# A decoder block on one core: x handed over transposed as well, gain vectors as columns, mixer weights packed by chunk, and a new order of the first transfers

**Profiler page.** The page is one execution under the profiler, slowest core; times in us unless marked ns, Lnnn a source line. Parts: engine busy times, 40 slices in busy tenths (PEclk is TensorE's granted clock), DMA queues, the critical chain, the costliest instruction groups (busy, mean ns, idle before and its releaser), DMA issues.

```text
span 1221.4 us, 12440 instructions
## 1 busy us (share of the span) xinstructions
PE 1143.5 (94%) x5360; PEld 588.4 (48%) x5361; DVE 392.4 (32%) x619; ACT 202.4 (17%) x273; POOL 8.4 (1%) x19
## 2 busy tenths in 40 slices
PE   7999999999999999989898988989999779989887
PEld 6788888874344343424342434343443344343336
DVE  6964765641132121303030403131302121221226
ACT  6464545430000010101010101010100000000115
POOL 0000010000000000000000000000000000000000
PEclk9999999999999999999999999999999989999999
DMA  9855345898999999999999999999999999999990
GB/s 346 317 173 170 114 168 206 357 427 367 399 420 427 428 428 428 428 429 428 427 427 428 428 423 428 428 427 427 427 428 428 429 425 427 427 429 425 421 372 35
DMA packets 57500, 457.25 MB, mean 374 GB/s; under 512 B 5466, under 2 KB 6874, under 8 KB 30370
## 3 DMA queue, kind: packets, MB, share of 16 engines
q1 hardware_dynamic: 55632, 453.26, 89.7%
q10 hardware_dynamic: 1810, 3.14, 0.8%
HBM read 455.34 MB, written 1.05 MB: 374 GB/s over the span
## 4 chain that ended last, share of the span: by engine, by line
PE 62%; DMA 33%; DVE 3%; issue 1%; ACT 0%; SPq 0%; DVEq 0%; ACTq 0%; POOLq 0%; POOL 0%
PE ps L674 61%; DMA ring<-in_w_down 27%; DMA ring<-in_w_gate_up 5%; DVE w_split L1481 1%; PE ps L681 1%; PE ps L982 0%; DMA const<-in_const 0%; PE ps L999 0%; DVE over_xn L1489 0%; SPq L627 0%; DVE ring L1773 0%; DVE ring L1536 0%; DVE B L1719 0%; DVE B L1723 0%; DVE B L1720 0%
## 5 line engine op out<-in xcount | busy, mean ns | idle before, releaser
L674 PE MATMUL ps<-ring,B 128*64 128x512 f32 (+1 forms) x2976 | 659.4, 597 | 50.3 <-DMA ring<-in_w_gate_up 34.2
L674 PEld LDWEIGHTS ps<-ring,B 128*64 128x64 f32 (+1 forms) x2976 | 226.7, 140 | 468.3 <-issue 463.7
L1719 DVE TENSOR_SCALAR B<-ps 128x1024 f32<-128x1024 f32 x16 | 19.6, 1225 | 462.1 <-PE ps L982 379.7
L674 PE MATMUL ps<-w_split,over_BhT 128*128 128x512 f32 x480 | 152.3, 393 | 0.9 <-DVE ring L1540 0.8
L1481 DVE TENSOR_TENSOR w_split<-ring,w_split 128x1024 fp32r<-128x1024 f32 x87 | 104.7, 1223 | 67.8 <-ACT w_split L1224 67.3
L1224 ACT CAST w_split<-ring 128x1024 fp32r<-128x1024 f32 x87 | 90.4, 1052 | 101.6 <-PE ps L674 99.0
L674 PE MATMUL ps<-w_split,over_xn 128*128 128x512 f32 x256 | 100.0, 390 | 0.0
L674 PEld LDWEIGHTS ps<-w_split,over_BhT 128*128 128x128 f32 x480 | 90.0, 189 | 19.9 <-DVE ring L1540 1.2
L1350 ACT COPY B<-ps 128x512 f32<-128x512 f32 x28 | 15.0, 588 | 508.4 <-PE ps L982 508.4
L674 PE MATMUL ps<-const,xn 128*128 128x128 f32 x512 | 61.6, 279 | 4.1 <-DVE const L1688 3.6
L674 PEld LDWEIGHTS ps<-const,xn 128*128 128x128 f32 x512 | 60.0, 196 | 6.8 <-issue 6.8
(11 more groups left out here) (166 smaller groups left out, 495.4 us busy)
## 6 DMA issues: line engine op xcount, KB each, us to landing
ring<-in_w_gate_up SPq DMA_DIRECT2D x118, 2048.0 KB, 32.4
ring<-in_w_down SPq DMA_DIRECT2D x56, 2048.0 KB, 31.8
ring<-in_w_in SPq DMA_DIRECT2D x28, 1024.0 KB, 5.4
ring<-in_w_gate_up SPq DMA_DIRECT2D x18, 1024.0 KB, 11.5
ring<-in_w_down SPq DMA_DIRECT2D x16, 1024.0 KB, 25.5
ring<-in_w_branch SPq DMA_DIRECT2D x8, 1024.0 KB, 6.9
ring<-in_w_out SPq DMA_DIRECT2D x4, 1024.0 KB, 5.0
ring<-in_w_ple_gate SPq DMA_DIRECT2D x4, 1024.0 KB, 19.9
```

What stands on the lines that cost most here:

```text
L674: return pe.matmul(out, lhsT, rhs, start=start, stop=stop, skip_group_check=True)
L1719: step(ve.tensor_scalar(gate, two_banks(0), LIMIT, None, ALU.min))
```

**Timings so far.**

| | us |
|---|---|
| median of 3 runs | 1223.81 (1223.16 to 1223.88) |
| span of the profiled execution, first to last instruction | 1221.4 |
| TensorE busy | 1143.5 (94% of the span) |
| VectorE busy | 392.4 (32%) |
| ScalarE busy | 202.4 (17%) |
| moved by DMA | 457.25 MB, mean 374 GB/s |

**Computes.**

```python
h = rms_norm(x, g_mix_norm[i])
proj = h @ w_in[i]                       # 1024 -> 7168 columns, 14 blocks of 512
q, k, v, g_ret, u_pool, gate_a, gate_b = jnp.split(proj, ...)
qh = rotary(q.reshape(B, S, RET_HEADS, RET_HEAD_DIM), positions)
kh = rotary(k.reshape(B, S, RET_HEADS, RET_HEAD_DIM), positions) * (RET_HEAD_DIM ** -0.5)
...
merged = jax.nn.sigmoid(gate_a) * branch_a + jax.nn.sigmoid(gate_b) * branch_b
x = x + merged @ w_out[i]
h2 = rms_norm(x, g_ffn_norm[i])
x = x + moe(h2, w_router[i], b_router[i], w_gate_up[i], b_gate_up[i], w_down[i], b_down[i])
h3 = rms_norm(x, g_ple_norm[i])
ple_gate = jax.nn.sigmoid(h3 @ w_ple_gate[i])
x = x + ple_gate * (p[i].astype(x.dtype) @ w_ple_proj[i])
return rms_norm(x, g_final)
```

**Patch.** The host hands over, beside x, a transposed x (`in_xT`, 128 x 8 x 256), the vectors and positions already as columns (128 x 50), and one array `in_mixer` of 43 chunks of 128 x 2048 floats that holds `w_in`, `w_pool`, `w_branch`, `w_out` and `w_ple_gate` in the order of their loading, so that a partition's 8 KB of a chunk lie together in memory (before, 2 KB). In the kernel the transposes of vectors and of x and the copies of the vectors are gone. SP asks in this order: first and second quarter of chunk 0, quarter 1 of xT, the rest of chunk 0, quarters 2 and 3 of xT, chunk 1, both tiles of x, chunk 2 and so on. ScalarE asks for the vectors, quarter 0 of xT, the early constants; the large constants and the bias follow in its stream behind the splits for blocks 0 and 1. TensorE begins with eight products of a blank 128x128 tile, and makes the first piece's products term by term for both tiles. The diff, cut to what the text speaks of:

```diff
+POSITIONS = 6 * KD
+VEC_COLUMNS = POSITIONS + TILES
+WARM_UP = 8
...
+        pos_int = vecs[:, POSITIONS:VEC_COLUMNS].bitcast(I32)
+        xT = cols(B[3])
+        blank = B[0][:, 0:P]
...
-            def load(c, src, k):
+            def load(c):
...
-                dst = ring[:, c % MIXER_SLOTS, :].rearrange("p (k n) -> p k n", k=k)
-                sp.dma_start(dst, src).then_inc(mixer_loaded[c % MIXER_SLOTS], 16)
+                sp.dma_start(ring[:, c % MIXER_SLOTS, :], t["mixer"][c]).then_inc(mixer_loaded[c % MIXER_SLOTS], 16)
+
+            def load_xT(part):
+                sp.dma_start(xT[:, 2 * part:2 * part + 2, :], t["xT"][:, 2 * part:2 * part + 2, :]).then_inc(xT_or_gate_loaded[part], 16)
+
+            for c in range(2):
+                columns = slice(c * N, (c + 1) * N)
+                sp.dma_start(ring[:, 0, columns], t["mixer"][0, :, columns]).then_inc(first_loaded[c], 16)
+            load_xT(1)
+            sp.dma_start(ring[:, 0, PIECE:], t["mixer"][0, :, PIECE:]).then_inc(mixer_loaded[0], 16)
+            load_xT(2)
+            load_xT(3)
+            load(1)
             for i in range(TILES):
                 sp.dma_start(x[:, i, :], t["x"][0, i * P:(i + 1) * P, :]).then_inc(x_loaded[i], 16)
...
+            for c in range(2, MIXER_CHUNKS):
+                load(c)
...
+            def first_products():
+                hi, lo = hT_parts
+                split = split_of(0)
+                for c in range(2):
...
+                    pe.wait_ge(hT_hi, c + 1)
...
+                    for i in range(TILES):
+                        mm(ps[:, i, :], hi[:, c, tokens[i]], split[:, 0, columns], c == 0, False)
...
-            pe.wait_ge(early_loaded, 16)
-
-            pe.wait_ge(vec_loaded, 16)
-            pe.transpose(ps[:, 0, 0:5 * KD], vec_rows, ident[0:5 * KD, 0:5 * KD])
...
-            for i in range(TILES):
-                pe.wait_ge(x_loaded[i], 16)
-            for j in range(4):
-                transpose_bank(x, 4 + j, j, xT_psum)
+            pe.wait_ge(blank_ready, 1)
+            for _ in range(WARM_UP):
+                mm(ps[:, 6, 0:P], blank, blank, True, True)
...
             column_block(4)
+            pe.wait_ge(early_loaded, 16)
             pe.wait_ge(rotated, 4)
...
-            e.dma_start(vec_block, t["vectors"]).then_inc(vec_loaded, 16)
+            e.dma_start(vecs[:, :], t["vectors"]).then_inc(vec_loaded, 16)
+            e.dma_start(xT[:, 0:2, :], t["xT"][:, 0:2, :]).then_inc(xT_or_gate_loaded[0], 16)
             e.dma_start(const[:, 0:EARLY], t["const"][:, 0:EARLY]).then_inc(early_loaded, 16)
...
+            def high_x(c):
+                nc.scalar.activation(hT_parts[0][:, c, :], xT[:, c, :], ACT.Copy,
+                                     scale=vecs[:, G_MIX + c:G_MIX + c + 1]).then_inc(hT_hi, 1)
+
+            e.wait_ge(vec_loaded, 16)
+            e.wait_ge(xT_or_gate_loaded[0], 16)
+            high_x(0)
+            e.wait_ge(first_loaded[0], 16)
             nc.scalar.copy(split_of(0)[:, 0, 0:N], piece_of(0)[:, 0:N]).then_inc(first_hi, 1)
+            high_x(1)
+            e.wait_ge(first_loaded[1], 16)
             nc.scalar.copy(split_of(0)[:, 0, N:], piece_of(0)[:, N:]).then_inc(hi_ready, 1)
             split[0] = 1
             for part in range(1, PARTS):
-                high(hT_parts, xT_psum, 0, G_MIX, hT_hi, 4, range(2 * part, 2 * part + 2))
+                e.wait_ge(xT_or_gate_loaded[part], 16)
+                for c in (2 * part, 2 * part + 1):
+                    high_x(c)
+                if part == 1:
+                    e.wait_ge(mixer_loaded[0], 16)
                 split_hi(part + 1)
-            e.dma_start(const[:, EARLY:], t["const"][:, EARLY:]).then_inc(const_loaded, 16)
-            for part in range(2):
-                e.dma_start(bias_raw[part * N_EXPERTS:(part + 1) * N_EXPERTS, :], t["b_gate_up"][0]).then_inc(bias_loaded, 16)
             split_hi(ahead(-1))
...
             for j in range(4):
                 split_hi(ahead(j))
+                if j == 0:
+                    e.dma_start(const[:, EARLY:], t["const"][:, EARLY:]).then_inc(const_loaded, 16)
+                if j == 1:
+                    for part in range(2):
+                        e.dma_start(bias_raw[part * N_EXPERTS:(part + 1) * N_EXPERTS, :], t["b_gate_up"][0]).then_inc(bias_loaded, 16)
...
-            dve.wait_ge(vec_loaded, 16)
-            step(ve.tensor_copy(pos_row, pos_int), pos_cast)
-            dve.wait_ge(vec_psum, 1)
-            step(ve.tensor_copy(vecs[:, 0:5 * KD], ps[:, 0, 0:5 * KD]))
...
+            ve.memset(blank, 0.0).then_inc(blank_ready, 1)
...
             split_lo(ahead(-1))
+            step(ve.tensor_copy(pos, pos_int))
+            dve.wait_ge(early_loaded, 16)
```

More of the change, by code:

```diff
@@ L327, in build @@
         more = ExpertSemaphores(sem, "more")
+        more.pair_done, more.order = sem("more_pair_done"), sem("more_order")
         used = first.chunk_used
@@ L656, in _ @@
                         load_late_down(pair, h, part)
[L657 to L663, removed]
+            for at, unit in enumerate(PLE_RAW):
+                sp.wait_ge(used, RING.raw_free[at])
+                sp.dma_start(ring[:, unit, :], t["mixer"][MIXER_CHUNKS + at]).then_inc(xT_or_gate_loaded[at], 16)
             for i in range(TILES):
@@ L691, in transpose16, with products @@
                     transpose_bank(src, 4 + j, j, done)
-            def products(piece, part, i, parts, n_bank, halves=None):
+            def products(piece, part, i, parts, n_bank):
                 hi, lo = parts
@@ L712, in project @@
                         pe.wait_ge(*ready(part))
-                    if block == 0 and part == 0:
-                        products(0, 0, 0, parts, n_bank, ((first_lo, 1), (lo_ready, 1)))
-                    else:
-                        pe.wait_ge(lo_ready, PARTS * block + part + 1)
-                        products(PARTS * block + part, part, 0, parts, n_bank)
-                    products(PARTS * block + part, part, 1, parts, n_bank).then_inc(piece_used, 1)
+                    pe.wait_ge(lo_ready, PARTS * block + part + 1)
+                    products(PARTS * block + part, part, 0, parts, n_bank)
+                    products(PARTS * block + part, part, 1, parts, n_bank).then_inc(piece_used, 1)
+            def first_products():
+                hi, lo = hT_parts
+                split = split_of(0)
+                for c in range(2):
+                    columns = slice(c * N, (c + 1) * N)
+                    tokens = [slice(i * P, (i + 1) * P) for i in range(TILES)]
+                    pe.wait_ge(hT_hi, c + 1)
+                    if c == 0:
+                        pe.wait_ge(first_hi, 1)
+                    else:
+                        pe.wait_ge(hi_ready, 1)
+                    for i in range(TILES):
+                        mm(ps[:, i, :], hi[:, c, tokens[i]], split[:, 0, columns], c == 0, False)
+                    if c == 0:
+                        pe.wait_ge(first_lo, 1)
+                    else:
+                        pe.wait_ge(lo_ready, 1)
+                    for i in range(TILES):
+                        mm(ps[:, i, :], hi[:, c, tokens[i]], split[:, 1, columns], False, False)
+                    pe.wait_ge(hT_ready, c + 1)
+                    for i in range(TILES):
+                        last = mm(ps[:, i, :], lo[:, c, tokens[i]], split[:, 0, columns], False, False)
+                last.then_inc(piece_used, 1)
             def project_by_tile(block, parts, n_bank, first_done):
@@ L1399, in _ @@
             for part in range(PARTS):
[L1400 removed]
+                high(tail_parts, xT_psum, 4, G_PLE, hT_hi, 0, (2 * part, 2 * part + 1))
                 split_hi(PARTS * PLE_BLOCK + part + 3)
@@ L1499, in _ @@
             for part in range(1, PARTS):
-                low(hT_parts, G_MIX, hT_hi, 0, hT_ready, 4, range(2 * part, 2 * part + 2))
+                for c in (2 * part, 2 * part + 1):
+                    low_x(c)
                 split_lo(part + 1)
             split_lo(ahead(-1))
+            step(ve.tensor_copy(pos, pos_int))
+            dve.wait_ge(early_loaded, 16)
             for i in range(TILES):
@@ new lines, in vectors, with chunks, halves @@
+    words[:, G_HG:G_HG + KD] = by_row.transpose(1, 0, 2).reshape(P, KD)
+    words[:, POSITIONS:] = np.asarray(inputs["positions"][0], np.int32).reshape(TILES, P).T
+    return words.view(np.float32)
+def chunks(inputs):
+    import numpy as np
+    def halves(w, columns):
+        block = w.reshape(2, KD // 2, P, -1)[:, :, :, columns]
+        return [half.transpose(1, 0, 2).reshape(P, SLOT) for half in block]
+    w_in, w_branch, w_out, w_gate = (np.asarray(inputs[n][0]) for n in ("w_in", "w_branch", "w_out", "w_ple_gate"))
+    made = []
+    for j, cb in enumerate(COLUMN_BLOCKS):
+        if j == POOL_AFTER:
+            made.append(np.asarray(inputs["w_pool"][0]).reshape(KD, P, SEQ).transpose(1, 0, 2).reshape(P, SLOT))
```

(10 more changed lines are left out.)

93 lines of the change are left out of this document (30 added, 63 removed).

**Predicted.** TensorE was taken to bound the span, with VectorE releasing block 2. Span 1221.4 plus 0.95 for block 2's later start, and 2.4 around it, gave 1224.8 us against 1223.8; range 1221.8 to 1226.6.

**Effect.** Change in run time: +0.17%.

| | before | after |
|---|---|---|
| median of 17 runs, us | 1223.83 (1223.14 to 1224.45) | 1225.81 |
| span of the profiled execution, us | 1221.4 | 1223.2 |
| first product of block 0, us | 10.96 | 7.05 |
| chunk 2 landed, us | 14.6 | 17.7 |
| block 2 begins, us | 34.84 | 36.79 |

The ratio of the runs is 1.0017, with a 95% interval of 1.001 to 1.0025: 2.0 us slower, a small change, but the interval lies wholly above 1. One of the 17 executions after took 1969.93 us at a mean granted clock of 0.55 and stays out of the ratio; the others lie between 1225.06 and 1226.63.

A forecast was written before the change was run, and what follows sets the result against it.

The forecast's parts named there:

- VectorE's release is what lets block 2 begin: Start of block 2: released by VectorE 15.4 us after it is through with piece 5, nearly unchanged by the edit.
- The shift arrives whole at the end: Mixer and expert stage: a shift of TensorE at 35 us reaches the end one to one.
- First product at 6.7: TensorE's start: first product at 6.7 instead of 10.96 us, 4.3 earlier, with the gain spent waiting before block 2.
- Chunk 2 becomes late: Weights for pieces 4 and 5: 1.0 MB more ahead, landing at 16.6 instead of 14.6 us, bounds 15.9 to 17.4.
- The chain behind chunk 2: ScalarE's casts and VectorE's subtractions of pieces 4 and 5, then a 0.25 us copy; angles begin at 20.3 us.
- Idle of 4 us before piece 6 and 2 before block 2: TensorE idles 4 us until piece 6 is ready at 28.35, then from 33.9 until block 2 at 35.8.
- Constants and bias, cost 0: Large constants and bias requested at about 30 and 35 us, wanted at 56.7; over 20 us of cover, cost 0.
- Packing: Mixer chunks in 8 KB instead of 2 KB rows: taken to move at 427 instead of 388 GB/s.
- Line rate from 512 bytes: Skill's rule: packing 2 KB rows speeds nothing, so chunk 2 lands at 17.4, time 1225.6; the working rejected it.
- Rival B: Chunk 2 lands by 14.4 and VectorE doesn't wait; angles begin 1.15 us earlier, time 1222.7; chance 0.15.
- C: Start of block 2: VectorE's order does not hold it, so 4.1 us come off, time 1219.7; chance 0.09.
- D: TensorE's idle before piece 6 brings back the lower clock; 1226.1 with 16 slow products, 1227.7 with 24; chance 0.11.

The follow-up runs named there:

- e1: Changed kernel with chunk 2 asked for before the two tiles of x instead of behind them; 1223.67 us, ratio to before 0.9999.
- e2: Changed kernel with chunk 3 asked for before chunk 2; 1228.21 us, ratio to before 1.0037.
- e7: Changed kernel with VectorE's angles moved into its waits for chunks 1 and 2; 1222.77 us, ratio to before 0.9992.
- e3: Changed kernel with both tiles of x asked for first, ahead of chunk 0; 1225.79 us, ratio to before 1.0017.
- e5: Changed kernel with the large constants and bias asked for at their old place, ahead of the later splits; 1228.27 us, ratio to before 1.0039.
- e4: Kernel before with only the mixer weights packed into 8 KB rows; 1225.01 us, ratio to before 1.0009.
- e10: Kernel before with packed chunks and the early constants asked for ahead of the vectors; 1222.98 us, ratio to before 0.9994.
- e11: Kernel before with only the large constants and bias asked for later, behind the splits for blocks 0 and 1; 1223.82 us, ratio 0.9999.
- e6: Changed kernel without the eight dummy products; 1225.91 us, ratio to before 1.0018.

**Why the prediction was right, and where it was off.**

The forecast was 0.95 us more, measured were 2.0, inside the range of 1221.8 to 1226.6 and on the forecast's side. The path was right, and one term of the sum, the landing of chunk 2, was too small by 1.1 us. Step by step:

- **VectorE's release is what lets block 2 begin.** Right; e1, e2 and e7 move it to both sides and the time follows.
- **The shift arrives whole at the end.** Right; the last column of the table.
- **First product at 6.7.** It came at 7.05. Its worth, 0 in the forecast, was 0 (e3).
- **Chunk 2 becomes late.** The mechanism is right, and this is the term that was mis-sized: landed 17.7, forecast 16.6, outside its own bounds of 15.9 to 17.4. Chunk 1 was late by as much (12.70, forecast 11.6). Two parts make it up. By 8 us 1.86 MB had been moved (0.43 and 1.43), where the working took over the 2.16 of before (0.58 and 1.58): 0.7 us at 427 GB/s. And the last byte, moved at about 16.35 (5.22 MB by 16 us), took 1.4 us to land instead of 1.0. The 16 increments of chunk 2's semaphore lie further apart: from 14.05 to 14.59 before, from 16.54 to 17.73 after. Why the DMA engines are less even after is not shown. The rates of the working held: 427 GB/s from 12 to 16. Both bounds were put on rates only, none on the ramp or the lag. The first stretches after:

```profile
0.00:4.00 4.00, 2.97 (x14) 2.99 (x16) 0.19 (x2) 1.50 (x3) 0.30 (x5) 1.00 0.43 108
4.00:8.00 4.00, 1.46 (x7) 0.94 (x7) 1.54 (x4) 2.10 (x5) 0.00 (x0) 0.94 1.01 357
8.00:12.00 4.00, 4.00 (x12) 3.14 (x12) 3.44 (x7) 2.45 (x5) 0.00 (x0) 0.64 1.02 413
12.00:16.00 4.00, 3.29 (x15) 2.41 (x14) 2.20 (x4) 2.80 (x4) 0.00 (x0) 1.00 1.03 427
```

- **The chain behind chunk 2.** Right to 0.1: 17.75 to 21.31 is 3.56 us, forecast 3.7 (16.6 to 20.3); the copy of the positions 0.16 and its step.
- **Idle of 4 us before piece 6 and 2 before block 2.** 3.2 and 1.6.
- **Constants and bias, cost 0.** Right for the change as made (nothing waits for them), but the working missed what the move protects: left where they were they would have cost 2.5 us (e5).
- **Packing.** The working took its faster rows as the whole effect. In the old order it also delays the early constants, by 1.7 us in the profiled run (e4, e10). In the new order nothing early waits for them; what packing is worth there is not shown, since no run has the new order with rows of 2 KB.
- **Line rate from 512 bytes** ("DMA: Bandwidth & Descriptors", Specifications, of the Trainium skill): the trace disagrees. From 8 to 20 us e4 moves 421 to 430 GB/s with 8 KB rows, where the kernel with 2 KB rows and no large constants beside them (e11) moves 386 to 393. Packing changed two things at once, the length of a row and the distance from one row to the next (28 KB in `w_in`, 8 KB packed); no run parts them. The late landing of chunk 2 at 17.7, near what the rule would give, has the other two reasons above, so that the rule's 1225.6 is nearer to 1225.81 than the forecast is luck.
- **Rival B** (chunk 2 in time) and **C** (the early start kept) did not come. **D** (the clock) was real as a mechanism: behind the idle before piece 6 it appears in e2, e5 and e6, whose 24 products before block 2 take 7.3 to 7.95 us, and not in the profiled run of the changed kernel. Its price was at most a few tenths of a us, because VectorE's release of block 2 was hardly earlier: at 39.57 for a start at 39.63 in e2, at 38.98 for 39.34 in e5.

**What to carry to other kernels.**

An early start is worth what the last of the engines gains at the first point where they meet; find that point, list what it needs from memory, and count the bytes ahead of it in every queue, since extra bytes put ahead cost their full transfer time even where all engines begin sooner. Where an engine then waits, look for work of its own that needs nothing of what it waits for: moving the angles and squares into such waits gave 4.9 us. And the same request can be free in one order and cost 2.5 us in another, so price a moved transfer against what is still under way when its first bytes move (3.7 and 3.4 us after the request in the kernel before and in e5), and count from the time the request goes out and not from where the engine's work stands.

**What the runs showed of the hardware that was not expected.**

- With work on both queues, each moved the same number of packets, whatever their size (a packet is one row here). From 17 to 20 us in e5 it was 64 rows of the large constants (q10, 12.4 KB, 0.82 MB) and 64 of chunks (q1, 8 KB, 0.46 MB). "DMA: Bandwidth & Descriptors", Queues, rings and completion order, of the Trainium skill has each engine alternate between queues by packets. The equal counts agree with it: turns by packets, not by bytes. From 16 to 20 us in the kernel before, with chunks in 2 KB rows:

```profile
q10 hardware_dynamic: 112, 1.43, 85.3%
q1 hardware_dynamic: 112, 0.23, 14.5%
```

- A small transfer on ScalarE's queue (96 KB in 768-byte rows) landed at 6.4 and 7.1 us beside 2 KB rows on SP's queue (before, e11) and at 8.2 beside 8 KB rows (e4), with the same bytes ahead of it. That the turns are what delays it is inferred; the runs show only its landing.
- The 16 increments of a 1 MB transfer's semaphore came 0.5 us apart, first to last, in the profile of the kernel before (chunk 2), 1.2 after, 1.5 in e1 and e2, and 3.1 in e5, where the constants cut in. The last of them is the landing.
- ScalarE's transfer requests go out ahead of its computing: L1258 stands behind the cast of piece 3 and was issued at 13.17, while that of piece 2 was starting. The order in which an engine's instructions are written is the order of its computing, but not of its requests.
- The lower clock came after idles of 3.64 and 3.66 us (e2, e5) and in e6 after one of 3.17, while the changed kernel's profiled run went through 3.17 us of idle without it, and yet ran its first ten products at the lower level behind 2.5 us of idle.
- The start with nine transfers of 25 to 512 KB ahead of the first full chunk moved 1.86 MB in 8 us; the one before, with four, moved 2.16. Whether the number of transfers or their rows did it was not tried.
